# An expert stage with a split down projection: three fp32r products in place of one fp32 product

## The chip, the cores and the metric
The kernel runs on one core of a Trainium2 chip. The metric is the device time of one execution in microseconds, lower is better. Three executions of the kernel before took 4443.94 to 4456.86 us, median 4456.19.

## The reference, cut to what matters
Two transformer blocks in float32. The changed part is the expert stage of the first block (1024 tokens of width 1024, 32 experts of inner width 256, the two best experts of the best group for each token):

```python
def expert_block(args):
    xb, e = args                                    # 128 rows of tokens, one expert
    hb = jax.nn.silu(xb @ w_gate[e]) * (xb @ w_up[e])   # 1024 -> 256
    return hb @ w_down[e]                               # 256 -> 1024

out = lax.map(expert_block, (buf.reshape(n_blocks, MOE_BLOCK, d), block_expert))
```

Only `hb @ w_down[e]` is computed in another way by the change.

## The kernel before, in words
The program is a row of stages, each with its own tiles and semaphores: input layers, attention, output layers with the router's logits, `mixture` (the expert stage, L799 to L1235), `middle_layers`, `delta`, a second attention and the closing layers. Only `mixture` is touched.

`mixture` first ranks the tokens (VectorE, TensorE), then works through one block of 128 token rows for each of the 32 experts (n = 0 to 31), and then through pairs of overflow blocks (n = 32, 33, ...) for experts that got more than 128 rows; how many pairs run is decided on the chip (`if_pair_used`). There is no planner: each engine has an order written out by hand, and semaphores tie them together.

For block n:
- SyncE loads the expert's gate and up weights (`load_gate_up`, 2 MB, ring of GR = 3 tiles `wgu`, free again when `low_weights` has read them) and down weights (`load_down`, 1 MB, ring of DR = 5 tiles `wd`, free again when TensorE's `down` is done with them). All loads are in one queue, in the order of L891 to L904.
- GpSimd gathers the block's 128 rows (`gather`, L908, ring of XR = 3 tiles `xb`).
- TensorE transposes the rows (`turn_x`, 8 of 128x128); ScalarE copies the result rounded to fp32r (`high_x`), VectorE subtracts to get the rest (`low_x`).
- The same for the weights: ScalarE writes `w_hi` in eight pieces of 512 (`high_weights`, L1085), VectorE `w_lo` in eight (`low_weights`, L945).
- TensorE forms gate and up as 8 x 3 products of the parts in fp32r (`gate_up`: hi with hi, hi with lo, lo with hi); ScalarE applies silu (`act_silu`), VectorE multiplies (`gated`), TensorE transposes the result (`turn_hid`, 2), ScalarE copies it to `hidT` in plain fp32 (`copy_hid`, L1098).
- TensorE's `down` (L1188) multiplies `hidT` with `wd` in fp32: 2 halves x 2 products of 128x512. ScalarE and VectorE copy one half each out of PSUM (`copy_out`), ScalarE issues the store (`store`, L1110), for which it waits for both halves.

Orders inside the loop over n: TensorE `turn_x(n+2)`, `turn_hid(n)`, `gate_up(n+1)`, `down(n)`. ScalarE `copy_hid(n)`, `high_x(n+2)`, first half of `high_weights(n+2)`, `act_silu(n+1)`, second half, `copy_out(n)`, `store(n)`. VectorE `low_x(n+2)`, first half of `low_weights(n+2)`, `gated(n+1)`, second half, `copy_out(n)`.

## Time and profile before
| | |
|---|---|
| median of three executions | 4456.19 us |
| profiled execution, span | 4450.7 us |
| its time outside the span | not told apart; the median lies 5.5 us above the span |
| TensorE busy | 4122.3 us, 93% |
| VectorE, ScalarE, GpSimd busy | 47%, 45%, 25% |
| expert stage | about 854 to 1262 us, its loop of 32 experts from 914 to 1228 us |
| period in the loop | 10.00 us an expert |

The engines' names in the rows: PE is TensorE (PEld its weight loads), DVE VectorE, ACT ScalarE, POOL GpSimd, SP SyncE; a q behind one is its queue that issues DMAs. L12 is line 12 of the kernel. `out<-in` names the tiles. An fp32 product stands in the trace as two records. What lies in brackets at the end of a row is the idle time of the engine before it and what ended it.

### The profile page before, as it was taken

How to read it: one execution, taken by the hardware profiler on the slowest of the kernel's cores; microseconds unless marked ns; L12 is line 12 of the kernel's file. 1: busy time of each engine (PE TensorE's matmuls, PEld its weight loads, DVE VectorE, ACT ScalarE, POOL GpSimd, SP SyncE). 2: the span in 40 equal slices, each digit the busy share in tenths (PEclk: the TensorE clock that was granted, in tenths of full speed). 3: DMA queues.
4: the chain of work that ended last, by engine and by line, in shares of the span. 5: the costliest groups of instructions: out<-in, count | busy, mean ns of one | idle time of the engine just before them, and what ended most of it. 6: DMA issues, size and time to landing. Idle time of an engine off the chain costs nothing. (4 is left out here: it accounts for less than half of the span.)

```text
span 4450.7 us, 58568 instructions
## 1 busy us (share of the span) xinstructions
PE 4122.3 (93%) x22855; PEld 3506.4 (79%) x22855; DVE 2081.2 (47%) x3441; ACT 2007.9 (45%) x3337; POOL 1113.5 (25%) x596
## 2 busy tenths in 40 slices
PE   8989998789959999997999997697999999999998
PEld 6879997667647777876999997597888768888886
DVE  4358773377743233304566658675234224000353
ACT  5258765257655554324555555465323233111232
POOL 0034430010032232112324234221641112222342
PEclk9999998799979999998999998898999999999999
DMA  3744215489963222222112111112653114222343
GB/s 124 254 119 105 48 39 210 168 348 420 393 209 105 95 90 76 86 80 90 35 44 58 35 56 51 63 39 82 230 174 115 65 52 147 67 76 71 130 147 102
DMA packets 299811, 544.94 MB, mean 122 GB/s; under 512 B 81763, under 2 KB 172771, under 8 KB 288483
## 3 DMA queue, kind: packets, MB, share of 16 engines
q1 hardware_dynamic: 281612, 475.08, 32.0%
q10 hardware_dynamic: 10720, 39.85, 2.3%
q0 software_dynamic: 7200, 26.22, 1.5%
q8 instruction: 184, 3.01, 0.3%
q14 instruction: 95, 0.78, 0.1%
HBM read 399.06 MB, written 142.02 MB: 122 GB/s over the span
## 5 line engine op out<-in xcount | busy, mean ns | idle before, releaser
L3281 POOL TENSOR_TENSOR end_w_lo<-end_w_raw,end_w_hi 128x1024 fp32r<-128x1024 f32 x144 | 353.5, 2463 | 837.0 <-ACT end_w_hi L3470 836.9
L3713 PE MATMUL end_ps<-end_xT_hi,end_w_hi 128*128 128x512 f32 (+1 forms) x896 | 344.8, 385 | 4.9 <-POOL end_w_lo L3281 2.5
L3713 PE MATMUL end_ps<-end_xT_lo,end_w_hi 128*128 128x512 f32 (+1 forms) x896 | 343.0, 383 | 0.0
L3713 PE MATMUL end_ps<-end_xT_hi,end_w_lo 128*128 128x512 f32 (+1 forms) x896 | 342.9, 383 | 0.0
L3470 ACT ACTIVATE end_w_hi<-end_w_raw 128x1024 fp32r<-128x1024 f32 x144 | 150.1, 1054 | 269.1 <-PE end_ps L3713 135.5
L2626 POOL TENSOR_TENSOR mid_w_lo<-mid_w_raw,mid_w_hi 128x1024 fp32r<-128x1024 f32 (+1 forms) x64 | 152.9, 2395 | 406.6 <-ACT mid_w_hi L2814 406.6
L2984 PE MATMUL mid_ps<-mid_w_hi,mid_xT_hi 128*128 128x512 f32 x576 | 229.3, 398 | 1.7 <-DVE mid_xT_lo L2688 1.7
L3442 DVE TENSOR_TENSOR end_rows<-end_rows,end_ps 128x512 f32<-128x512 f32 x44 | 30.2, 687 | 417.6 <-PE end_ps L3713 417.6
L2984 PE MATMUL mid_ps<-mid_w_hi,mid_xT_lo 128*128 128x512 f32 x576 | 225.0, 391 | 0.0
L2984 PE MATMUL mid_ps<-mid_w_lo,mid_xT_hi 128*128 128x512 f32 x576 | 224.9, 391 | 0.0
L3713 PE MATMUL end_ps<-end_w_hi,end_xT_hi 128*128 128x512 f32 x544 | 214.4, 394 | 0.0
L3713 PE MATMUL end_ps<-end_w_hi,end_xT_lo 128*128 128x512 f32 x544 | 212.1, 390 | 0.0
L3713 PE MATMUL end_ps<-end_w_lo,end_xT_hi 128*128 128x512 f32 x544 | 211.7, 389 | 0.0
L3713 PEld LDWEIGHTS end_ps<-end_xT_hi,end_w_hi 128*128 128x128 f32 x896 | 169.6, 189 | 38.2 <-POOL end_w_lo L3281 3.3
L3713 PEld LDWEIGHTS end_ps<-end_xT_lo,end_w_hi 128*128 128x128 f32 x896 | 169.6, 189 | 32.5
L3713 PEld LDWEIGHTS end_ps<-end_xT_hi,end_w_lo 128*128 128x128 f32 x896 | 169.7, 189 | 32.3
L1824 PE MATMUL delta_ps<-delta_invT,delta_L 128*128 128x128 f32 x1536 | 193.5, 283 | 0.0
L1824 PEld LDWEIGHTS delta_ps<-delta_invT,delta_L 128*128 128x128 f32 x1536 | 187.9, 200 | 1.4 <-ACT delta_invT L1743 0.7
L950 DVE SCALAR_TENSOR_TENSOR moe_w_lo<-moe_wgu,moe_gcol,moe_w_hi 128x512 fp32r<-128x512 f32 x272 | 185.4, 744 | 7.7 <-ACT moe_w_hi L1090 7.7
L336 ACT ACTIVATE att_pT_hi<-att_pT_ps 128x512 fp32r<-128x512 f32 x256 | 139.1, 596 | 99.8 <-PE att_pT_ps L36 99.7
L1829 PE MATMUL delta_ps<-delta_inv,delta_Z 128*128 128x128 f32 x1536 | 182.9, 275 | 0.7 <-ACT delta_Z L1746 0.7
L1829 PEld LDWEIGHTS delta_ps<-delta_inv,delta_Z 128*128 128x128 f32 x1536 | 177.0, 192 | 0.9 <-ACT delta_Z L1746 0.9
(577 smaller groups left out, 11026.9 us busy)
## 6 DMA issues: line engine op xcount, KB each, us to landing
moe_wgu<-in_w_gate_up SPq DMA_DIRECT2D x34, 2048.0 KB, 12.2
moe_wd<-in_w_down SPq DMA_DIRECT2D x34, 1024.0 KB, 14.6
mid_w_raw<-in_w_in SPq DMA_DIRECT2D x60, 512.0 KB, 4.1
end_w_raw<-in_w_ffn_in SPq DMA_DIRECT2D x88, 256.0 KB, 3.2
end_w_raw<-in_w_ffn_out SPq DMA_DIRECT2D x44, 512.0 KB, 3.7
expert_rows<-moe_out ACTq DMA_DIRECT2D x34, 512.0 KB, 11.3
in_tail<-mid_y SPq DMA_DIRECT2D x56, 256.0 KB, 2.2
qkvT<-mid_conv SPq DMA_DIRECT2D x24, 512.0 KB, 4.4
```

The lines of the kernel that those rows point to most:

```text
L336: act.activation(pT_hi[:, m % 2, at, u * P:(u + 1) * P], pT_ps[:, at], ACT.Copy).then_inc(hi_p, 1)
L950: dve.scalar_tensor_tensor(out=w_lo[:, n % 2, k], in0=wgu[:, n % GR, k], scalar=gcol[:, k:k + 1], in1=w_hi[:, n % 2, k].bitcast(F32), op0= ...
L1824: ins = pe.matmul(bank(half_bank[b])[:, m], L[:, w % 2, 4 * b + m], invT[:, 4 * b + m], start=True, stop=True)
L1829: ins = pe.matmul(bank(full_bank[b])[:, m], Z[:, 4 * b + m], inv[:, w % 2, 4 * b + m], start=True, stop=True)
L2626: pool.tensor_tensor(w_lo[:, c % 2, 2 * q:2 * q + 2, 0:wid], w_raw[:, 2 * q:2 * q + 2, 0:wid], w_hi[:, c % 2, 2 * q:2 * q + 2, 0:wid].bitc ...
L2984: ins = pe.matmul(o_, lhsT, rhs, start=(k == 0 and part == 0), stop=(k == KC - 1 and part == 2))
L3281: pool.tensor_tensor(halves(w_lo, piece), w_raw[:, 2 * q:2 * q + 2], halves(w_hi, piece).bitcast(F32), ALU.subtract).then_inc(w_split, 1)
L3442: dve.tensor_tensor(rows[:, slot], rows[:, slot], bank, ALU.mult).then_inc(bank_out[G % 4], 1)
L3470: act.activation(halves(w_hi, piece), w_raw[:, 2 * q:2 * q + 2], ACT.Copy).then_inc(w_hi_set, 1)
L3713: ins = pe.matmul(o_, lhsT, rhs, start=(k == 0 and part == 0), stop=(k == KC - 1 and part == 2))
```

## The change
The down projection becomes three fp32r products like gate and up. ScalarE rounds the down weights into `wd_hi` (`high_down`, one instruction of 2048 elements a partition, two tiles), GpSimd subtracts into `wd_lo` (`low_down`, one instruction of the same size, one tile), `hidT` is kept as `hidT_hi` (ScalarE) and `hidT_lo` (VectorE, `low_hidden`). `wd` has two tiles in place of five and comes free when `low_down` is done. The gathers of GpSimd run five blocks ahead, each behind a `low_down`. The order of the loads on SyncE's queue changes with it.

```diff
--- before.py
+++ after.py
@@ -803,7 +803,7 @@
     KC, F = w_gate_up.shape[2], w_gate_up.shape[4]
     K, FC = KC * P, F // P
     blocks, more = NE + OV, OV // 2
-    GR, DR, XR = 3, 5, 3
+    GR, DR, XR = 3, 2, 3
     RUNS = ((0,), tuple(range(1, more)))
     with Stage(nc, name) as st:
         lg = st.sb("lg", [P, NT, NG])
@@ -832,7 +832,9 @@
         w_hi, w_lo = (st.sb(n, [P, 2, KC, 2 * F], F32R) for n in ("w_hi", "w_lo"))
         wd = st.sb("wd", [P, DR, FC, K])
         silu, hid = st.sb("silu", [P, 2, F]), st.sb("hid", [P, 2, F])
-        hidT = st.sb("hidT", [P, 2, FC, P])
+        wd_hi = st.sb("wd_hi", [P, 2, FC, K], F32R)
+        wd_lo = st.sb("wd_lo", [P, FC, K], F32R)
+        hidT_hi, hidT_lo = (st.sb(n, [P, 2, FC, P], F32R) for n in ("hidT_hi", "hidT_lo"))
         x_ps = st.ps("x_ps", [P, KC, P])
         gu_ps = st.ps("gu_ps", [P, 2, 2 * F])
         hid_ps = st.ps("hid_ps", [P, 4, P])
@@ -849,6 +851,7 @@
         picked_slots, listed, idx_set = st.sem("picked_slots"), st.sem("listed"), st.sem("idx_set")
         gu_in, down_in, stored = st.sems_of("gu_in", GR), st.sems_of("down_in", DR), st.sems_of("stored", 2)
         x_hi, x_lo, w_hi_set, w_split = (st.sem(s) for s in ("x_hi", "x_lo", "w_hi_set", "w_split"))
+        wd_hi_set, wd_split, hidT_split = (st.sem(s) for s in ("wd_hi_set", "wd_split", "hidT_split"))
         x_turned, gu_done, silu_done, hid_set, hid_turned, hidT_set, down_done, out_act, out_dve = (
             st.sem(s) for s in ("x_turned", "gu_done", "silu_done", "hid_set", "hid_turned", "hidT_set", "down_done", "out_act", "out_dve"))
 
@@ -872,7 +875,7 @@
 
                 def load_down(n, e):
                     if n >= DR:
-                        sp.wait_ge(down_done, n - DR + 1)
+                        sp.wait_ge(wd_split, n - DR + 1)
                     sp.dma_start(wd[:, n % DR], w_down[e].rearrange("e p k n -> p (e k) n")).then_inc(down_in[n % DR], 16)
 
                 def load_pair(i):
@@ -890,13 +893,12 @@
                     sp.dma_start(gcol[:], column(gain)).then_inc(turn_in, 16)
                 for n in range(GR):
                     load_gate_up(n, slice(n, n + 1))
+                    if n < DR:
+                        load_down(n, slice(n, n + 1))
+                for n in range(DR, NE):
+                    if GR <= n + 1 < NE:
+                        load_gate_up(n + 1, slice(n + 1, n + 2))
                     load_down(n, slice(n, n + 1))
-                for n in range(GR, DR):
-                    load_down(n, slice(n, n + 1))
-                for n in range(GR, NE):
-                    load_gate_up(n, slice(n, n + 1))
-                    if n >= DR:
-                        load_down(n, slice(n, n + 1))
                 sp.wait_ge(chosen, 1)
                 for run in RUNS:
                     with if_pair_used(sp, kept, run[0]):
@@ -910,14 +912,27 @@
                         pool.wait_ge(x_turned, n - XR + 1)
                     pool.indirect_dma_start(xb[:, n % XR], None, xn_rows, bass.IndirectOffsetOnAxis(idx[:, n:n + 1], 0)).then_inc(x_in[n % XR], 16)
 
+                def low_down(n):
+                    pool.wait_ge(wd_hi_set, n + 1)
+                    if n:
+                        pool.wait_ge(down_done, n)
+                    pool.tensor_tensor(wd_lo[:], wd[:, n % DR], wd_hi[:, n % 2].bitcast(F32), ALU.subtract).then_inc(wd_split, 1)
+
                 pool.wait_ge(idx_set, 1)
+                for n in range(5):
+                    gather(n)
                 for n in range(NE):
-                    gather(n)
+                    low_down(n)
+                    if n + 5 < NE:
+                        gather(n + 5)
                 pool.wait_ge(chosen, 1)
                 for run in RUNS:
                     with if_pair_used(pool, kept, run[0]):
-                        for n in range(NE + 2 * run[0], NE + 2 * run[-1] + 2):
-                            gather(n)
+                        for i in run:
+                            for n in (NE + 2 * i, NE + 2 * i + 1):
+                                gather(n)
+                            for n in (NE + 2 * i, NE + 2 * i + 1):
+                                low_down(n)
 
             @block.vector
             def _(dve):
@@ -955,6 +970,12 @@
                     if n >= 2:
                         dve.wait_ge(hid_turned, n - 1)
                     dve.tensor_tensor(hid[:, n % 2], silu[:, n % 2], gu_ps[:, n % 2, F:], ALU.mult).then_inc(hid_set, 1)
+
+                def low_hidden(n):
+                    dve.wait_ge(hidT_set, n + 1)
+                    if n >= 2:
+                        dve.wait_ge(down_done, n - 1)
+                    dve.tensor_tensor(hidT_lo[:, n % 2], hid_ps[:, 0:FC], hidT_hi[:, n % 2].bitcast(F32), ALU.subtract).then_inc(hidT_split, 1)
 
                 def copy_out(n):
                     dve.wait_ge(down_done, n + 1)
@@ -1052,6 +1073,7 @@
                 low_x(1)
                 gated(0)
                 for n in range(NE):
+                    low_hidden(n)
                     if n + 2 < NE:
                         low_x(n + 2)
                         low_weights(n + 2, range(KC // 2))
@@ -1071,7 +1093,9 @@
                             low_weights(n + 1, range(KC))
                             gated(n)
                             gated(n + 1)
+                            low_hidden(n)
                             copy_out(n)
+                            low_hidden(n + 1)
                             copy_out(n + 1)
 
             @block.scalar
@@ -1099,7 +1123,13 @@
                     act.wait_ge(hid_turned, n + 1)
                     if n >= 2:
                         act.wait_ge(down_done, n - 1)
-                    act.activation(hidT[:, n % 2], hid_ps[:, 0:FC], ACT.Copy).then_inc(hidT_set, 1)
+                    act.activation(hidT_hi[:, n % 2], hid_ps[:, 0:FC], ACT.Copy).then_inc(hidT_set, 1)
+
+                def high_down(n):
+                    act.wait_ge(down_in[n % DR], 16 * (n // DR + 1))
+                    if n >= 2:
+                        act.wait_ge(down_done, n - 1)
+                    act.activation(wd_hi[:, n % 2], wd[:, n % DR], ACT.Copy).then_inc(wd_hi_set, 1)
 
                 def copy_out(n):
                     act.wait_ge(down_done, n + 1)
@@ -1122,6 +1152,7 @@
                 high_weights(1, range(KC))
                 high_x(0)
                 high_x(1)
+                high_down(0)
                 act_silu(0)
                 for n in range(NE):
                     copy_hid(n)
@@ -1132,6 +1163,8 @@
                         act_silu(n + 1)
                     if n + 2 < NE:
                         high_weights(n + 2, range(KC // 2, KC))
+                    if n + 1 < NE:
+                        high_down(n + 1)
                     copy_out(n)
                     store(n)
                 for u in range(2):
@@ -1145,6 +1178,8 @@
                             high_weights(n, range(KC))
                             high_x(n + 1)
                             high_weights(n + 1, range(KC))
+                            high_down(n)
+                            high_down(n + 1)
                             act_silu(n)
                             act_silu(n + 1)
                             copy_hid(n)
@@ -1180,21 +1215,23 @@
                 def turn_hid(n):
                     pe.wait_ge(hid_set, n + 1)
                     if n:
-                        pe.wait_ge(hidT_set, n)
+                        pe.wait_ge(hidT_split, n)
                     for k in range(FC):
                         ins = turn(pe, hid_ps[:, k], hid[:, n % 2, k * P:(k + 1) * P], ident)
                     ins.then_inc(hid_turned, 1)
 
                 def down(n):
-                    pe.wait_ge(hidT_set, n + 1)
-                    pe.wait_ge(down_in[n % DR], 16 * (n // DR + 1))
+                    pe.wait_ge(hidT_split, n + 1)
+                    pe.wait_ge(wd_split, n + 1)
                     if n:
                         pe.wait_ge(out_act, n)
                         pe.wait_ge(out_dve, n)
                     for h in range(2):
+                        at = slice(h * BANK, (h + 1) * BANK)
                         for k in range(FC):
-                            ins = pe.matmul(out_ps[:, h], hidT[:, n % 2, k], wd[:, n % DR, k, h * BANK:(h + 1) * BANK],
-                                            start=(k == 0), stop=(k == FC - 1))
+                            for part, (xx, ww) in enumerate(((hidT_hi, wd_hi[:, n % 2]), (hidT_hi, wd_lo), (hidT_lo, wd_hi[:, n % 2]))):
+                                ins = pe.matmul(out_ps[:, h], xx[:, n % 2, k], ww[:, k, at], start=(k == 0 and part == 0),
+                                                stop=(k == FC - 1 and part == 2))
                     ins.then_inc(down_done, 1)
 
                 pe.wait_ge(picked, 1)
```

## Rows read from the trace of the kernel before
**Rows 1.** Busy time by stretch: length, PE, PEld, DVE, ACT, POOL, PEclk, DMA share, GB/s.
```profile
1190.00:1200.00 10.00, 10.00 (x43) 7.07 (x42) 7.70 (x12) 7.17 (x12) 0.93 (x1) 1.00 1.03 428
1000.00:1190.00 190.00, 190.00 (x799) 134.28 (x798) 145.09 (x210) 136.31 (x228) 17.71 (x19) 1.00 1.01 420
```
**Rows 2.** Timeline of TensorE over one expert: start us, us, engine, line, tiles.
```profile
1003.24 1.04 PE L36 MATMUL moe_x_ps<-moe_ident,moe_xb 128*128 128x128 f32 x8
...
1004.25 0.48 PE L1176 MATMUL moe_gu_ps<-moe_w_hi,moe_xT_hi 128*128 128x512 f32 x1
...
1009.81 3.59 PE L1196 MATMUL moe_out_ps<-moe_wd,moe_hidT 128*128 128x512 f32 x8
...
1013.24 1.04 PE L36 MATMUL moe_x_ps<-moe_ident,moe_xb 128*128 128x128 f32 x8
```
**Rows 3.** DMA issues on the page: count, KB each, median us to landing.
```profile
moe_wgu<-in_w_gate_up SPq DMA_DIRECT2D x34, 2048.0 KB, 12.2
moe_wd<-in_w_down SPq DMA_DIRECT2D x34, 1024.0 KB, 14.6
```
**Rows 4.** Timeline of ScalarE and VectorE over the same expert.
```profile
1003.44 0.60 ACT L1108 ACTIVATE moe_out<-moe_out_ps 128x512 f32<-128x512 f32 x1 [0.60 <-PE moe_out_ps L1196]
1003.75 0.68 DVE L963 COPY moe_out<-moe_out_ps 128x512 f32<-128x512 f32 x1
...
1004.52 0.33 ACTq L1113 DMA_DIRECT2D expert_rows<-moe_out  x1
...
1004.95 0.38 ACT L1102 ACTIVATE moe_hidT<-moe_hid_ps 128x256 f32<-128x256 f32 x1 [0.92 <-PE moe_hid_ps L36]
...
1005.23 1.02 ACT L1083 ACTIVATE moe_xT_hi<-moe_x_ps 128x1024 fp32r<-128x1024 f32 x1
...
1006.14 2.56 ACT L1090 ACTIVATE moe_w_hi<-moe_wgu,moe_gcol 128x512 fp32r<-128x512 f32 x4
...
1006.29 1.22 DVE L943 TENSOR_TENSOR moe_xT_lo<-moe_x_ps,moe_xT_hi 128x1024 fp32r<-128x1024 f32 x1 [1.85 <-ACT moe_xT_hi L1083]
...
1007.43 2.73 DVE L950 SCALAR_TENSOR_TENSOR moe_w_lo<-moe_wgu,moe_gcol,moe_w_hi 128x512 fp32r<-128x512 f32 x4
...
1010.00 0.38 ACT L1096 ACTIVATE moe_silu<-moe_gu_ps 128x256 f32<-128x256 f32 x1 [1.31 <-PE moe_gu_ps L1176]
...
1010.28 2.55 ACT L1090 ACTIVATE moe_w_hi<-moe_wgu,moe_gcol 128x512 fp32r<-128x512 f32 x4
1010.42 0.42 DVE L957 TENSOR_TENSOR moe_hid<-moe_silu,moe_gu_ps 128x256 f32<-128x256 f32 x1 [0.26 <-ACT moe_silu L1096]
...
1011.10 2.74 DVE L950 SCALAR_TENSOR_TENSOR moe_w_lo<-moe_wgu,moe_gcol,moe_w_hi 128x512 fp32r<-128x512 f32 x4 [0.26 <-ACT moe_w_hi L1090]
```
**Rows 5.** Groups by line: ScalarE with 2048 elements, busy us, mean ns, idle.
```profile
L1708 ACT ACTIVATE delta_EGB<-delta_GB 128x2048 f32<-128x2048 f32 x8 | 15.2, 1902 | 0.0
```
**Rows 6.** Timeline of GpSimd, then of VectorE, in the stage after the experts.
```profile
1278.60 4.63 POOL L2626 TENSOR_TENSOR mid_w_lo<-mid_w_raw,mid_w_hi 128x1024 fp32r<-128x1024 f32 x2
...
1297.48 2.81 POOL L2626 TENSOR_TENSOR mid_w_lo<-mid_w_raw,mid_w_hi 128x1024 fp32r<-128x1024 f32 x1 [2.50 <-ACT mid_w_hi L2814]
...
1281.68 2.65 DVE L2668 SCALAR_TENSOR_TENSOR mid_conv<-mid_raw,gates,mid_conv 128x1024 f32<-128x1024 f32 x1 [22.02 <-DMA mid_raw<-expert_rows,dest]
1284.36 1.28 DVE L2672 SCALAR_TENSOR_TENSOR mid_conv<-mid_raw,gates,mid_conv 128x1024 f32<-128x1024 f32 x1
...
1298.34 1.22 DVE L2688 TENSOR_TENSOR mid_xT_lo<-mid_ps,mid_xT_hi 128x1024 fp32r<-128x1024 f32 x1 [0.26 <-ACT mid_xT_hi L2835]
```
**Rows 7.** Timeline of VectorE and GpSimd in the closing layers.
```profile
4333.02 1.28 DVE L3351 TENSOR_TENSOR end_xT_lo<-end_ring,end_xT_hi 128x512 fp32r<-128x512 f32 x2
...
4334.02 2.54 POOL L3281 TENSOR_TENSOR end_w_lo<-end_w_raw,end_w_hi 128x1024 fp32r<-128x1024 f32 x1 [2.00 <-ACT end_w_hi L3470]
...
4334.22 2.88 DVE L3351 TENSOR_TENSOR end_xT_lo<-end_ring,end_xT_hi 128x512 fp32r<-128x512 f32 x1
```
**Rows 8.** Timeline of TensorE at the last of the 32 experts.
```profile
1224.21 3.70 PE L1196 MATMUL moe_out_ps<-moe_wd,moe_hidT 128*128 128x512 f32 x8 [1.46 <-ACT moe_hidT L1102]
```

## Prediction
> **What bounds the kernel now.** The changed stage is a pipeline of one expert after the other. I read the busy time by stretch first. For 190 us TensorE has no gap (190.00 of 190.00, clock at its full level of 2.4 GHz), VectorE is busy 145.09/19 = 7.64 us an expert and ScalarE 136.31/19 = 7.17; but the DMA share is 1.01 too, at 420 GB/s [rows 1]. So two resources are full at once. The timeline of one expert shows how TensorE fills its 10.00 us: transposes 1003.24 to 1004.25 (1.01), 24 gate/up products 1004.25 to 1009.81 (5.56), the down projection 1009.81 to 1013.24 (3.43) [rows 2]. The down projection's four fp32 products stand as 8 records, 3.43/8 = 0.43 us each; a split product of the same shape takes 5.56/24 = 0.23.
>
> DMA moves per expert 2048 + 1024 KB of weights [rows 3], 512 KB gathered and 512 KB stored (128 rows of 4 KB each): 4.19 MB, which at 10.00 us is the 419 GB/s seen. The most in a busy stretch is 428 [rows 1], so its floor is 4.19/0.428 = 9.8 us an expert.
>
> The other engines' order is what the change strains. Take as 0 the end of VectorE's `copy_out` (1003.75 + 0.68 = 1004.43) and read the rest against it [rows 4]: ScalarE stores at 0.1, `copy_hid` starts at 0.52 and `high_x` ends at 1.82, the first `high_weights` half ends at 4.27, then silu, 1.3 us late because it waits for gate/up. After silu's start s: second half to s+2.83. VectorE: `low_x`, then `low_weights` 3.00 to 5.73, `gated`, second half 2.74 long, `copy_out`.
>
> **The change part by part.**
> TensorE: 12 split products at 0.23 (2.73 us) for 3.43: 0.70 less, 9.30 an expert. Over 32 experts at most 22 us, and only if nothing else stands above 9.30. DMA already does, at 9.8. The Trainium skill ("DMA: Bandwidth & Descriptors", Where 436 GB/s comes from) gives a ceiling of 435 GB/s, by which the floor would be an estimated 9.64; the trace stays under it with 428.
>
> ScalarE: `high_down`, 2048 elements from SBUF, 1.90 us [rows 5]. It stands behind the second `high_weights` half, ahead of `copy_out`, store and the next `copy_hid`. ScalarE then has 7.17 + 1.90 = 9.07 us of work: no bound alone.
>
> VectorE: `low_hidden` 0.42 (as `gated`, the same 256 elements, one input in PSUM [rows 4]), in a place where it waits for `high_x` anyway; cost nothing while that wait (1004.43 to 1006.29) stands. Total 8.06 us.
>
> GpSimd: `low_down`, 2048 elements of a subtraction. Two such of 1024 in a row took 4.63 us [rows 6]; one instruction of 2048 has one start fewer, so 4.55 to 4.63, and I take 4.6. It was idle but for one gather an expert, 17.71/19 = 0.93 us [rows 1], so the work itself is covered. What is not: both its inputs lie in SBUF, and so do those of VectorE's `low_weights` (`wgu`, `w_hi`). A VectorE operation with two SBUF inputs, 1.28 us when alone, took 2.65 when it started at 1281.68 while the subtraction on GpSimd ran to 1283.23; 1.55 until that end and then 1.10, so it waited for the end. A VectorE operation with one input in PSUM (1298.34) kept its 1.22 beside GpSimd [rows 6]. And who goes first [rows 7]: VectorE has two subtractions back to back (4333.02 to 4334.30), GpSimd's starts at 4334.02, and the third of VectorE, issued at 4334.22, takes 2.88 instead of 0.68: GpSimd gets in at the first boundary and holds to its end at 4336.56. The Trainium skill says the same as a rule ("SBUF — State Buffer", Who interferes with whom): the shared port pair is an exclusive lock for a whole instruction, taken also by a VectorE instruction with two SBUF inputs against a GpSimd one that reads SBUF. It speaks against this change, and this trace agrees (2.65 against 1.28; 2.88 against 0.68).
>
> So GpSimd's 4.6 and VectorE's 8 x 0.68 = 5.4 us exclude each other: 10.0 us an expert before anything else, and VectorE's other work fits beside GpSimd only where the order puts it there. Now one expert's schedule.
> *Period after one in which the subtraction is already over.* `low_weights` 3.00 to 5.73, `gated` to 6.1, second half 6.0 to 8.7, `copy_out` to 9.35. ScalarE: silu no longer waits for TensorE (it has 9.30 of work and gets ahead), s = 4.2; second half to 7.0, `high_down` to 8.85. GpSimd starts at 8.9, right behind `low_weights`: period 9.35, and it ends at 13.5, that is 4.15 into the next.
> *The next.* First half blocked from 3.00 to 4.15, ends 6.76; `gated` 7.1; the second half's four start at 7.03, 7.70, 8.37, 9.04. `high_down` ends at 8.85 as before, GpSimd asks at 8.9, gets in at 9.1 and holds to 13.65; the fourth ends at 14.25, `copy_out` at 14.85. Period 14.85, and GpSimd was done 1.2 us before its end: the first case again.
> They alternate, 12.1 us on average. TensorE (9.30) fits with 2.8 us an expert to spare, in idle stretches of 1.3 to 2.5 us: waits for `wd_split` at the down projection (it starts at 4.15 in the long period), for the last `low_weights`, and for `gated`. DMA at 12.1 us needs 347 GB/s and is no bound.
>
> Experts 2 to 31 are split inside the loop: 29 periods run from the first to the last `copy_out` with such work. The first is a long one (GpSimd's second subtraction lies at its start), so 15 x 14.85 + 14 x 9.35 = 353.7 us for 290.0: +63.7.
>
> The edges. Start: ScalarE's first `copy_out` ends at s + 4.65 + 0.60 = s + 5.3, where VectorE's ended at s + 4.4 (1010.00 to 1014.43), +0.9. `low_down(0)` needs `high_down(0)`, which lies behind `high_x(1)` on ScalarE; both are done before gate/up of expert 1 ends, nothing. End of the loop: `wd_lo` has one buffer, so the last subtraction waits for the down projection before it: 2.9 (down projection of expert 30) + 4.6 + 2.7 and 0.3 of hand-overs = 10.5 us from the last full period to the end of the 32 experts. Now it is 13.5: the products end at 1224.21 + 3.70 = 1227.9 [rows 8], and the last full period ends 21 periods after 1004.43, at 1214.4. That is -3.0. The overflow pair (34 loads for 32 experts, so one pair runs [rows 3]): two `high_down` stand ahead of both silus, 3.8, and the second subtraction between the down projections, partly behind `low_weights` of the pair: +2 (0 to +8).
> Sum: 63.7 + 0.9 - 3.0 + 2 = 63.6, +64. The span is 4450.7, the median 5.5 above it; I add to the median: 4456 + 64 = 4520.
>
> The queues that move. SP: down loads wait for `wd_split` and stand between gate/up loads, so gate/up n+4 goes out only when `low_down` of n is done, some 6 us later than now. It has two periods (over 20 us) before its first use, and lands in 12.2 [rows 3] at full load; at 12.1 us a period the load is lighter. Down weights have about as long. Nothing. If periods were 9.8 this slack would be thin. GpSimd's queue: `gather` n+5 stands behind `low_down` n, 5 us later than now, with two periods to go before its transposes: nothing.
>
> **The rivals.**
> A. *GpSimd gets in once every period* (chance 0.12). If GpSimd asks 0.9 us earlier, or `low_weights` runs as much later, the short period is cut too: 9.35 + 4.6 = 13.95 each, +115, 4570. Against it: 8.9 against the last start at 8.0. A TensorE clock that falls in the idle stretches would cost in the same direction.
> B. *GpSimd waits for a pause of VectorE* (0.15). Then only the first half is delayed: 7.03 + 2.7 + 0.6 = 10.35 a period, 29 x 0.35 = +10, with the edges' +4 it is +14: 4470. For: long streams of `low_weights`; against: [rows 7].
> C. *No exclusion in this form* (0.15): `low_weights` has a per-partition scalar, and PSUM and buffers differ. Then the loop over two experts, silu to the end of `high_down` 4.65, subtraction with hand-over 4.7, down, transposes, gate/up to the next silu 2.73 + 1.01 + 5.56 + 0.19 = 9.49, gives 18.84/2 = 9.4, TensorE 9.30, and DMA stands last at 9.8: 29 x -0.2 = -6, less depth of prefetch and edges +4: 4454, no change. Against: L2668 is the same operation with the same kind of scalar [rows 6].
> D. *TensorE is the bound and takes its gain* (0.03): 9.30 a period, -20, 4436. It needs 451 GB/s, which no busy stretch here shows.
>
> **How the numbers follow.** Forecast 0.55, A 0.12, B 0.15, C 0.15, D 0.03. The forecast's own range is 4495 to 4550 (a subtraction of 4.3 to 5 us, long periods in 12 to 20 of 29). The range over cases goes from 4468 (B in) to 4578 (A in) and leaves out C and D. About 13 us (0.3%) is what a measurement tells from no change: slower 0.80 (forecast, A, most of B), same 0.16, faster 0.04.
>
> **What would show it.** In the changed profile: VectorE's `low_weights` with single instructions of some 5 us beside a mean of 0.74 now; `moe_wd_lo` about 4.6 us each, 34 times; `copy_out` of VectorE at distances that alternate near 9.4 and 14.9; TensorE busy below 80% in the stage; DMA near 350 GB/s; `moe_out_ps` products 12 x 0.23 an expert. I am wrong if the periods are even at 10 us or less (C), or if `low_weights` keeps its 0.74; wrong in size if every period is cut or none is.

## The result and the profile after

The changed kernel takes 4495.94 us (median of 4 runs, 4480.08 to 4498.65), the kernel before 4453.92 beside it: +42.0 us, ratio 1.009 [1.0071, 1.011]. The forecast was 4520. The sign holds and the whole time has two thirds of the forecast's size, but the loop, where the forecast stood, has only +24.6 us for +63.7. The profiled execution is the one of 4498.65 us, its span 4496.9.

I divided both traces at the ends of VectorE's `copy_out` of experts 0, 29 and 31 and of the second expert of the pair (us; sums over many rows):

| stretch | before | after | forecast | measured |
|---|---|---|---|---|
| stage start to `copy_out`(0) | 69.9 | 69.8 | +0.9 | -0.1 |
| 29 periods of the loop | 290.0 | 314.6 | +63.7 | +24.6 |
| tail, experts 30 and 31 | 14.2 | 17.9 | -3.0 | +3.7 |
| overflow pair | 31.0 | 38.3 | +2 | +7.3 |
| end of the stage | 8.5 | 7.6 | 0 | -0.9 |

That is +34.5 in the stage. The other 11.7 of the spans' 46.2 lie in stages that the change doesn't touch (+5.2 ahead of it, +6.5 behind it). Over all profiled kernels of this study these scatter by 12 us ahead of the stage (847.9 to 859.8) and by 25 behind it (3178.8 to 3204.2), whatever was changed in it. So for the small effects below I read the stage's own stretches, and a time only as a whole.

The grouped lines of the kernel after (count, then busy time and mean ns) show the two engines that share the work. `low_weights` means 902 ns where [rows 4] has four in 2.73; the new subtraction 4.8 us:
```profile
L965 DVE SCALAR_TENSOR_TENSOR moe_w_lo<-moe_wgu,moe_gcol,moe_w_hi 128x512 fp32r<-128x512 f32 x272 | 229.1, 902 | 0.3 <-ACT moe_w_hi L1114 0.3
L919 POOL TENSOR_TENSOR moe_wd_lo<-moe_wd,moe_wd_hi 128x2048 fp32r<-128x2048 f32 x34 | 163.7, 4815 | 178.7 <-ACT moe_wd_hi L1132 172.3
```
The windows (length, busy time of PE, PEld, DVE, ACT, POOL, granted clock, DMA share, GB/s) answer to [rows 1]. There are two regimes: from 1000 to 1070 us TensorE is busy 83% and DMA moves 349 GB/s; from 1090 to 1200 it is 96% and 419.
```profile
1000.00:1070.00 70.00, 57.87 (x271) 45.06 (x270) 61.45 (x70) 50.68 (x76) 34.98 (x12) 1.00 0.89 349
1090.00:1200.00 110.00, 105.22 (x507) 84.96 (x506) 94.32 (x133) 96.16 (x144) 68.80 (x22) 1.00 1.01 419
```
VectorE's timeline in the first regime (start, duration) answers to [rows 4]. The `COPY` ends at 1002.04, 1016.67 and 1025.97: periods of 14.63 and 9.30. The long one holds four `low_weights` of 7.08 us together, the short one four of 2.73:
```profile
1001.36 0.68 DVE L984 COPY moe_out<-moe_out_ps 128x512 f32<-128x512 f32 x1
...
1005.04 3.70 DVE L965 SCALAR_TENSOR_TENSOR moe_w_lo<-moe_wgu,moe_gcol,moe_w_hi 128x512 fp32r<-128x512 f32 x4
1008.66 0.41 DVE L972 TENSOR_TENSOR moe_hid<-moe_silu,moe_gu_ps 128x256 f32<-128x256 f32 x1
1008.99 7.08 DVE L965 SCALAR_TENSOR_TENSOR moe_w_lo<-moe_wgu,moe_gcol,moe_w_hi 128x512 fp32r<-128x512 f32 x4
1015.99 0.68 DVE L984 COPY moe_out<-moe_out_ps 128x512 f32<-128x512 f32 x1
...
1022.63 2.73 DVE L965 SCALAR_TENSOR_TENSOR moe_w_lo<-moe_wgu,moe_gcol,moe_w_hi 128x512 fp32r<-128x512 f32 x4
1025.29 0.68 DVE L984 COPY moe_out<-moe_out_ps 128x512 f32<-128x512 f32 x1
```
GpSimd's timeline beside it: its subtractions start 8.86 after the first `copy_out` and again right behind the second half in the short period, as forecast:
```profile
1010.90 4.61 POOL L919 TENSOR_TENSOR moe_wd_lo<-moe_wd,moe_wd_hi 128x2048 fp32r<-128x2048 f32 x1 [3.33 <-ACT moe_wd_hi L1132]
...
1025.53 4.59 POOL L919 TENSOR_TENSOR moe_wd_lo<-moe_wd,moe_wd_hi 128x2048 fp32r<-128x2048 f32 x1 [8.64 <-ACT moe_wd_hi L1132]
```
What was not forecast: the alternation lasts for 12 periods only (15.38, then 9.30 and 14.62 in turn), the 13th is 10.27, and the other 16 are 10.00 each, the period of before. Where it changes, ScalarE's timeline reads:
```profile
1073.19 0.58 ACT L1138 ACTIVATE moe_out<-moe_out_ps 128x512 f32<-128x512 f32 x1
1073.89 0.33 ACTq L1143 DMA_DIRECT2D expert_rows<-moe_out  x1
1074.60 0.38 ACT L1126 ACTIVATE moe_hidT_hi<-moe_hid_ps 128x256 fp32r<-128x256 f32 x1 [0.83 <-DVE moe_out L984]
...
1080.95 1.91 ACT L1132 ACTIVATE moe_wd_hi<-moe_wd 128x2048 fp32r<-128x2048 f32 x1
```
`copy_out` had ended at 1073.81. `copy_hid` starts 0.79 behind it, where it is 0.51 to 0.52 in the other periods, so `high_down` ends at 9.05 and not at 8.78. GpSimd asks at 9.13, and VectorE's last `low_weights` has started at 8.94 (the views of VectorE and GpSimd):
```profile
1077.07 3.42 DVE L965 SCALAR_TENSOR_TENSOR moe_w_lo<-moe_wgu,moe_gcol,moe_w_hi 128x512 fp32r<-128x512 f32 x4
...
1080.75 2.72 DVE L965 SCALAR_TENSOR_TENSOR moe_w_lo<-moe_wgu,moe_gcol,moe_w_hi 128x512 fp32r<-128x512 f32 x4
1083.40 0.67 DVE L984 COPY moe_out<-moe_out_ps 128x512 f32<-128x512 f32 x1
```
```profile
1082.94 5.01 POOL L919 TENSOR_TENSOR moe_wd_lo<-moe_wd,moe_wd_hi 128x2048 fp32r<-128x2048 f32 x1 [3.61 <-ACT moe_wd_hi L1132]
```
Nothing of VectorE's is cut; GpSimd's record is 5.01 in place of 4.6, since it waits 0.4 for VectorE's last one to end. It then ends 3.88 into the next period, not 4.15. There the last `low_weights` starts at 8.66, and GpSimd's usual 8.86 is behind that: the even pattern holds itself. In the alternation the same 8.86 stands against 8.94 in the long period. A margin of 0.08 us decides between 14.63/9.30 and 10.00. (DMA is as full in the even pattern, 1.01 at 419 GB/s, but e1 and e5 below show periods of 9.87, so it is close to the bound and not the bound.)

Last, the tail. TensorE's timeline at expert 31, and the window behind it:
```profile
1255.81 0.76 PE L1233 MATMUL moe_out_ps<-moe_wd_hi,moe_hidT_hi 128*128 128x512 f32 x1 [4.53 <-POOL moe_wd_lo L919]
1256.37 0.63 PE L1233 MATMUL moe_out_ps<-moe_wd_lo,moe_hidT_hi 128*128 128x512 f32 x1
1256.80 0.63 PE L1233 MATMUL moe_out_ps<-moe_wd_hi,moe_hidT_lo 128*128 128x512 f32 x1
```
```profile
1256.00:1261.00 5.00, 5.00 (x12) 3.57 (x12) 0.00 (x0) 0.00 (x0) 1.74 (x2) 0.50 0.99 389
```
TensorE waits 4.53 us for the single `wd_lo`, and then works at a granted clock of 0.50 (1.2 of 2.4 GHz): the products follow each other at 0.43 instead of 0.23, 2.4 us on twelve.

The pair has the same wait once more. ScalarE's and TensorE's timelines:
```profile
1268.65 1.02 ACT L1107 ACTIVATE moe_xT_hi<-moe_x_ps 128x1024 fp32r<-128x1024 f32 x1 [6.76 <-DMA expert_rows<-moe_out]
```
```profile
1294.94 0.47 PE L1233 MATMUL moe_out_ps<-moe_wd_hi,moe_hidT_hi 128*128 128x512 f32 x1 [4.53 <-POOL moe_wd_lo L919]
```
From `copy_out` 31 to 32 it takes 28.9 us for 25.7 before; ScalarE's wait for the last store is 3.0 longer (6.76 for 3.77). From 32 to 33 it takes 9.3 for 5.4: TensorE waits 4.53 for the second subtraction, which can start only when the down projection before it is done. In the window behind it (1295 to 1300) the granted clock is 0.66.

### The profile page after: what moved, and what is told of

It is laid out like the page before. It is cut to its first block and busy times, and to the rows that moved or that the text cites. A ratio compares the mean times of both kernels' runs of the same rounds, so it can differ in the third digit from the quotient of the medians.

```text
span 4496.9 us, 59039 instructions
## 1 busy us (share of the span) xinstructions
PE 4115.1 (92%) x22991; PEld 3533.3 (79%) x22991; DVE 2139.2 (48%) x3475; ACT 2062.5 (46%) x3371; POOL 1283.4 (29%) x630
## 5 line engine op out<-in xcount | busy, mean ns | idle before, releaser
L965 DVE SCALAR_TENSOR_TENSOR moe_w_lo<-moe_wgu,moe_gcol,moe_w_hi 128x512 fp32r<-128x512 f32 x272 | 229.1, 902 | 0.3 <-ACT moe_w_hi L1114 0.3
L919 POOL TENSOR_TENSOR moe_wd_lo<-moe_wd,moe_wd_hi 128x2048 fp32r<-128x2048 f32 x34 | 163.7, 4815 | 178.7 <-ACT moe_wd_hi L1132 172.3
L3750 PEld LDWEIGHTS end_ps<-end_xT_hi,end_w_hi 128*128 128x128 f32 x896 | 169.7, 189 | 38.3 <-POOL end_w_lo L3318 3.3
```

The costliest lines, as they stand in the source:

```text
L919: pool.tensor_tensor(wd_lo[:], wd[:, n % DR], wd_hi[:, n % 2].bitcast(F32), ALU.subtract).then_inc(wd_split, 1)
L965: dve.scalar_tensor_tensor(out=w_lo[:, n % 2, k], in0=wgu[:, n % GR, k], scalar=gcol[:, k:k + 1], in1=w_hi[:, n % 2, k].bitcast(F32), op0= ...
L3750: ins = pe.matmul(o_, lhsT, rhs, start=(k == 0 and part == 0), stop=(k == KC - 1 and part == 2))
```

## The experiments

Theory: GpSimd's subtraction and VectorE's `low_weights` exclude each other while both read SBUF, and the period follows from which of them gets the pause. Diffs are against the changed kernel. Medians are of 4 to 10 runs, the ratios against the kernel before on the same chip. Loop, tail and pair are the stretches of the table.

**e1: the same order, hardly any subtraction.** Only 16 of the 1024 columns are subtracted (the rest of `wd_lo` stays zero).
```diff
-  pool.tensor_tensor(wd_lo[:], wd[:, n % DR], wd_hi[:, n % 2]..., ALU.subtract)
+  pool.tensor_tensor(wd_lo[:, :, 0:16], wd[:, n % DR, :, 0:16], wd_hi[:, n % 2, :, 0:16]..., ALU.subtract)
```


> GpSimd's subtraction is cut to 32 of 2048 elements a partition (the rest of wd_lo stays zero, so this part of the product is left out); every wait and order stays. Theory (GpSimd and VectorE exclude each other when both read two SBUF inputs): no low_weights instruction is longer than 0.8 us, no alternation, the period falls to 9.8 us, where DMA stands, and the time to about 4450. Rival (the shallow ring of down weights, or the longer queues of ScalarE and SyncE, cause the loss): periods stay near what they are, the time near 4490.

4450.32 us, ratio 0.9992 [0.9981, 1.0003]. `low_weights` means 745 ns over its 272, and the loop takes 282.5. Its windows:
```profile
930.00:1010.00 80.00, 80.00 (x399) 67.24 (x399) 68.59 (x106) 76.22 (x114) 9.64 (x16) 1.00 1.01 423
1110.00:1190.00 80.00, 76.40 (x370) 62.55 (x370) 63.94 (x97) 71.58 (x105) 7.74 (x14) 1.00 1.01 423
```
First TensorE is the bound: periods of 9.30 to 9.33 nine times, with weights that were loaded ahead. Then DMA is, until the last period: 9.87 most often (9.67 to 10.9), TensorE with gaps, 4.19 MB in 9.87 = 425 GB/s, and ScalarE waits for `wgu` in 7 of the 8 experts of the second window. So rivals D and C are both real and hidden under the exclusion. Without it the loop gains 7.5 us, and the pair (36.7 for 31.0) gives most of it back.

**e2: GpSimd as long, but only writing.** Three memsets of `wd_lo` in place of the subtraction (the low part of the down weights is zero).
```diff
-  pool.tensor_tensor(wd_lo[:], ..., ALU.subtract).then_inc(wd_split, 1)
+  for i in range(2):
+      pool.memset(wd_lo[:].bitcast(F32), 0.0).then_inc(cleared, 1)
+      pool.wait_ge(cleared, 2 * n + i + 1)
+  pool.memset(wd_lo[:].bitcast(F32), 0.0).then_inc(wd_split, 1)
```


> GpSimd's subtraction is replaced by three fills of wd_lo one behind the other (the subtraction is left out), which keep GpSimd busy for about as long (4 to 5.5 us) but read nothing from SBUF. Theory (exclusion by what is read): VectorE's low_weights keep 0.74 us, periods 9.8 to 10, time about 4450 to 4458. Rival 1 (any GpSimd work blocks VectorE): same long instructions as in the changed kernel, 4480 or more. Rival 2 (wd_lo is just late for TensorE): periods above 10 without long VectorE instructions.

4466.91, ratio 1.0031 [1.0021, 1.004]. GpSimd's and VectorE's timelines overlap and neither is slower (115 `low_weights` start beside a memset; the mean of all is 745 ns):
```profile
1004.93 3.68 POOL L920 MEMSET moe_wd_lo<- 128x2048 f32 x2 [3.75 <-ACT moe_wd_hi L1135]
1008.67 1.81 POOL L922 MEMSET moe_wd_lo<- 128x2048 f32 x1
```
```profile
1008.29 2.73 DVE L968 SCALAR_TENSOR_TENSOR moe_w_lo<-moe_wgu,moe_gcol,moe_w_hi 128x512 fp32r<-128x512 f32 x4
```
So it is GpSimd's reading that excludes, not its being busy or its writing. The time is 9 us over what I expected: the loop is 289.5 (periods of 9.93 and 10.05: with 5.5 us on GpSimd the loop over two experts would stand above DMA; this is argued, not shown), and tail and pair are 20.3 and 41.3. I had left the edges out.

**e11: one input on GpSimd.** Two copies of `wd` into `wd_lo` (`wd_lo` then holds the whole weights and not what rounding left).
```diff
-  pool.tensor_tensor(wd_lo[:], ..., ALU.subtract).then_inc(wd_split, 1)
+  pool.tensor_copy(wd_lo[:], wd[:, n % DR]).then_inc(cleared, 1)
+  pool.wait_ge(cleared, n + 1)
+  pool.tensor_copy(wd_lo[:], wd[:, n % DR]).then_inc(wd_split, 1)
```


> The changed kernel with GpSimd's subtraction replaced by two copies of the down weights in a row (so the small part of the product is wrong), one SBUF input each, together about 4.6 us. Theory (what excludes VectorE is that GpSimd reads SBUF, whatever the number of inputs): single low_weights instructions of 2 to 5 us return and periods are uneven, 4470 to 4500. Rival (only GpSimd operations with two inputs exclude): low_weights keep 0.74 us, periods of 10 us or less.

4463.95, ratio 1.0036 [1.002, 1.0052]; loop 285.6. My numbers for the theory are missed: no single `low_weights` lasts over 1.08 us, and the time is below 4470. The grouped line of VectorE, then one case in GpSimd's and VectorE's timelines:
```profile
L967 DVE SCALAR_TENSOR_TENSOR moe_w_lo<-moe_wgu,moe_gcol,moe_w_hi 128x512 fp32r<-128x512 f32 x272 | 188.5, 753 | 5.1 <-ACT moe_w_hi L1116 4.2
```
```profile
1108.08 1.90 POOL L921 CAST moe_wd_lo<-moe_wd 128x2048 fp32r<-128x2048 f32 x1
```
```profile
1109.47 3.04 DVE L967 SCALAR_TENSOR_TENSOR moe_w_lo<-moe_wgu,moe_gcol,moe_w_hi 128x512 fp32r<-128x512 f32 x4
1112.76 2.73 DVE L967 SCALAR_TENSOR_TENSOR moe_w_lo<-moe_wgu,moe_gcol,moe_w_hi 128x512 fp32r<-128x512 f32 x4
```
25 `low_weights` start beside a copy. 22 of them end 0.54 us after GpSimd's end, whatever their length (0.74 to 1.08 us); the other three started in a copy's last 0.2 us and keep 0.75. Beside e2's memsets none got longer. So one input read from SBUF is enough to exclude. It costs little (753 ns) since two copies last 3.8 us, not 4.6, and are nearly over when VectorE comes.

**e4: GpSimd asks before VectorE's last two.** Two of the eight `high_weights` go behind `high_down`.
```diff
-  high_weights(n + 2, range(KC // 2, KC))
+  high_weights(n + 2, range(KC // 2, KC - 2))
   if n + 1 < NE:
       high_down(n + 1)
+  if n + 2 < NE:
+      high_weights(n + 2, range(KC - 2, KC))
```


> The changed kernel with high_down two low pieces earlier in ScalarE's order (ahead of the last two high_weights), so GpSimd asks 1.2 us earlier. Theory: GpSimd gets in between VectorE's second-half instructions in every period, each is 9.3 + 4.6 = 13.9 us, 29 x 3.9 = +113, with the edges 4570 to 4580. Rival (an earlier wd_lo helps TensorE): faster than the changed kernel.

4583.45, ratio 1.0296 [1.0279, 1.0313]. Every period is now cut, 14.01 each, loop 406.8: rival A, priced 13.95 in the prediction. In GpSimd's and VectorE's timelines it is one blocked instruction, which ends 0.54 us after GpSimd's end at 1021.59:
```profile
1017.02 4.57 POOL L919 TENSOR_TENSOR moe_wd_lo<-moe_wd,moe_wd_hi 128x2048 fp32r<-128x2048 f32 x1 [8.06 <-ACT moe_wd_hi L1132]
```
```profile
1017.58 4.55 DVE L965 SCALAR_TENSOR_TENSOR moe_w_lo<-moe_wgu,moe_gcol,moe_w_hi 128x512 fp32r<-128x512 f32 x1 [0.82 <-ACT moe_w_hi L1114]
```

**e3: GpSimd asks later, by work that is added.** A ScalarE copy of 256 elements (0.41 us) into an unused buffer stands ahead of `high_down`. (ScalarE also waits for `chosen` once, ahead of `high_down(0)`; the stretch up to `copy_out`(0) takes 69.7 us, 69.9 before.)
```diff
   def high_down(n):
       ...
+      act.activation(cmpo[:, ...], wd[:, n % DR, 0, ...], ACT.Copy)
       act.activation(wd_hi[:, n % 2], wd[:, n % DR], ACT.Copy).then_inc(wd_hi_set, 1)
```


> The changed kernel with one idle copy of 256 elements (0.28 us) on ScalarE ahead of each high_down. Theory (two stable patterns, chosen by whether GpSimd asks before or after VectorE's last low_weights has started; 0.28 us puts it after): periods of 10.0 us from the start, none of 14.6, loop 290 us as before the change, time about 4465 although work was added. Rival (the switch to 10.0 us comes from something else, DMA or the clock): periods of 14.6 and 9.3 as in the changed kernel, 4495 or slower.

4470.38, ratio 1.0036 [1.0024, 1.0047]: some 25 us faster than the changed kernel with more work in it, 22.9 of them in the loop. It is even from the start (11.33, then 10.00; one of 10.18), loop 291.7. Timelines of GpSimd and VectorE: GpSimd asks at 1023.95, 9.17 behind the `copy_out` that ended at 1014.78, and VectorE's last is under way; the period is 10.00.
```profile
1023.95 4.71 POOL L919 TENSOR_TENSOR moe_wd_lo<-moe_wd,moe_wd_hi 128x2048 fp32r<-128x2048 f32 x1 [3.91 <-ACT moe_wd_hi L1133]
```
```profile
1014.11 0.67 DVE L984 COPY moe_out<-moe_out_ps 128x512 f32<-128x512 f32 x1
...
1017.77 3.42 DVE L965 SCALAR_TENSOR_TENSOR moe_w_lo<-moe_wgu,moe_gcol,moe_w_hi 128x512 fp32r<-128x512 f32 x4
...
1021.46 2.73 DVE L965 SCALAR_TENSOR_TENSOR moe_w_lo<-moe_wgu,moe_gcol,moe_w_hi 128x512 fp32r<-128x512 f32 x4
1024.11 0.67 DVE L984 COPY moe_out<-moe_out_ps 128x512 f32<-128x512 f32 x1
```

**e12: GpSimd asks 0.43 us earlier.** `high_down` copies 1536 of 2048 elements (1.48 us for 1.91; the rest of `wd_hi` stays zero, so the split is coarser there).
```diff
+  pool.memset(wd_hi[:].bitcast(F32), 0.0).then_inc(cleared, 1)   # once, before the loop
-  act.activation(wd_hi[:, n % 2], wd[:, n % DR], ACT.Copy)
+  act.activation(wd_hi[:, n % 2, :, 0:768], wd[:, n % DR, :, 0:768], ACT.Copy)
```


> The changed kernel with high_down over 1536 of the 2048 elements (the high part of the rest is zero, the low part takes it all), 0.45 us shorter, so GpSimd asks about 8.4 us after copy_out in place of 8.86. Theory: that is after the last low_weights start of a short period (7.95) and before that of an even one (8.66), so 14.6 and 9.3 alternate over all 29 periods and the even pattern can't be entered: loop 290 + 59 to 64 us, time 4515 to 4525, slower although ScalarE does less. Rival (the switch to even periods comes with time, from DMA or the store queue): even periods from the middle on as in the changed kernel, 4480 to 4500.

4513.42, ratio 1.0143 [1.0126, 1.016]; loop 341.5. Shorter work, and 24 us slower than the changed kernel beside it on the same chip (changed_again, 4489.52), the loop 26.9. In the long periods GpSimd asks at 8.43 and VectorE's last starts at 8.64: the margin is 0.21, not the 0.5 that 8.94 would give, for an earlier ask also ends earlier in the next period (so 14.34, not 14.62). The late `copy_hid` comes at the same 13th period (idle 1.21 ahead of `hidT_lo`, 0.93 else) and shifts the ask to 8.71, behind 8.65: one period of 9.99. In the next the last starts at 8.67 and GpSimd asks at 8.43 again, so the alternation of 14.34 and 9.30 comes back at once. GpSimd's timeline: it had to wait once (5.16) and not again.
```profile
1067.29 4.73 POOL L919 TENSOR_TENSOR moe_wd_lo<-moe_wd,moe_wd_hi 128x2048 fp32r<-128x2048 f32 x1 [8.21 <-ACT moe_wd_hi L1134]
...
1076.88 5.16 POOL L919 TENSOR_TENSOR moe_wd_lo<-moe_wd,moe_wd_hi 128x2048 fp32r<-128x2048 f32 x1 [3.47 <-ACT moe_wd_hi L1134]
```

**changed_again: does the switch come at the same place?** No edit.

> The changed kernel as it is, once more. Theory (a late store issue of some 0.28 us in a long period ends the alternation for good): copy_out distances of 14.6 and 9.3 up to one long period in which copy_hid starts about 0.8 us after copy_out in place of 0.52, and 10.0 from there on; in which expert that comes may differ from the first profile, and each pair of uneven periods before it costs 3.9 us. The two runs so far near 4496 and the one at 4480 would differ by four pairs. Rival: the change of pattern always comes at the same expert or falls back later.

4489.52, ratio 1.0091 [1.0074, 1.0108]; loop 314.7. The same 13th period, the same 0.28 (ScalarE's timeline: the issue of the store, then `copy_hid` 0.43 behind it, and 0.70 at the switch):
```profile
1059.18 0.33 ACTq L1143 DMA_DIRECT2D expert_rows<-moe_out  x1
1059.61 0.38 ACT L1126 ACTIVATE moe_hidT_hi<-moe_hid_ps 128x256 fp32r<-128x256 f32 x1 [5.88 <-DVE moe_out L984]
...
1068.48 0.33 ACTq L1143 DMA_DIRECT2D expert_rows<-moe_out  x1
1069.18 0.39 ACT L1126 ACTIVATE moe_hidT_hi<-moe_hid_ps 128x256 fp32r<-128x256 f32 x1 [0.82 <-DVE moe_out L984]
```
So it belongs to the program, not to chance. Within the 29 periods `copy_hid` is late by 0.27 to 0.29 once: behind the store of expert 12 in all kernels with the changed kernel's instructions in ScalarE's loop (e8 and e12 too), of 17 in e3, e9, e10 and in e4 (each with something more in ScalarE's loop), and of 7 in the kernel before and in e5 (no `high_down`). It isn't the only delay of this kind. In the changed kernel `copy_hid` is late by 0.28 behind the store of expert 30 too, and the step behind `high_x` by 0.28 at expert 6; in e3 steps of ScalarE are late by 0.25 to 0.29 at experts 5, 11, 17, 22 and 28, each at another instruction. In e3 that is about every sixth expert. It tells only where the instruction that is held up decides who asks first. The place goes with ScalarE's program; the cause was not tried.

**e8: the fp32 down projection back, the split kept.** Four products with `hidT_hi` and `wd_hi` in fp32 (the low parts are computed and not used).
```diff
-  for part, (xx, ww) in enumerate(((hidT_hi, wd_hi[:, n % 2]), (hidT_hi, wd_lo), (hidT_lo, wd_hi[:, n % 2]))):
-      ins = pe.matmul(out_ps[:, h], xx[:, n % 2, k], ww[:, k, at], ...)
+  ins = pe.matmul(out_ps[:, h], hidT_hi[:, n % 2, k].bitcast(F32), wd_hi[:, n % 2, k, at].bitcast(F32), ...)
```


> The changed kernel with TensorE's down projection as one fp32 product again (of the rounded parts, the two small products are left out); ScalarE, VectorE, GpSimd and SyncE work as in the changed kernel. Theory (TensorE's 0.70 us an expert is worth nothing beside the exclusion): the time of the changed kernel within its spread, 4480 to 4505. Rival (the saving is worth its 20 us, hidden under a larger loss): 4510 to 4520.

4463.05, ratio 1.0027 [1.0014, 1.004], below both of the ranges that I expected (4480 to 4505, 4510 to 4520). The window over 190 us:
```profile
1000.00:1190.00 190.00, 190.00 (x800) 134.07 (x799) 162.63 (x229) 168.16 (x249) 113.12 (x37) 1.00 1.01 421
```
TensorE is full again and the loop takes 291.3. The faster products bring not nothing but a loss: with the slow ones silu waits for gate/up once more (in 13 of 27 experts, 2.9 us in all), ScalarE runs less far ahead, and GpSimd asks at 9.25 in the second period and still at 8.95 in the last. That is always behind VectorE's last start at 8.67, and the even pattern stands from the first periods (11.03, then 10.01).

**e6: the subtraction in eight pieces of 256.**
```diff
-  pool.tensor_tensor(wd_lo[:], ..., ALU.subtract).then_inc(wd_split, 1)
+  for i in range(8):
+      at = slice(i % 4 * 256, (i % 4 + 1) * 256)
+      ins = pool.tensor_tensor(wd_lo[:, i // 4, at], wd[:, n % DR, i // 4, at], wd_hi[:, n % 2, i // 4, at]..., ALU.subtract)
+  ins.then_inc(wd_split, 1)
```


> The changed kernel with GpSimd's subtraction in eight instructions of 256 elements. Theory (the exclusion is held per instruction): no low_weights longer than about 1.5 us, the periods of 14.6 and 9.3 are gone, and the sum of both engines' subtractions stands: 10.0 to 10.5 us a period, 4465 to 4485. Rival (exclusion is not per instruction but for the whole run of GpSimd): the same alternation, 4495.

4492.14, ratio 1.0093 [1.0074, 1.0112]; loop 314.0, no better. No `low_weights` lasts over 1.23 us, but the two engines now take turns piece by piece, 94 of the 272 end 0.55 behind a piece, and the mean of both goes up (grouped lines):
```profile
L968 DVE SCALAR_TENSOR_TENSOR moe_w_lo<-moe_wgu,moe_gcol,moe_w_hi 128x512 fp32r<-128x512 f32 x272 | 223.5, 882 | 0.3 <-ACT moe_w_hi L1117 0.3
L921 POOL TENSOR_TENSOR moe_wd_lo<-moe_wd,moe_wd_hi 128x256 fp32r<-128x256 f32 x272 | 222.9, 854 | 122.0 <-ACT moe_wd_hi L1135 100.2
```
Eight pieces are 6.8 us on GpSimd for 4.6: 165 of the 272 take 0.72 to 0.74 us, which makes 5.8 to 5.9 for eight without any wait, and the rest is turns; the periods are 10.1 to 11.8, 10.8 on average. The theory's numbers for it (10.0 to 10.5 a period, 4465 to 4485) were too low: I had counted neither the start of each piece nor that every turn costs both sides.

**e5: the ring alone.** All of the split is undone, two down weights in flight stay.
```diff
-  sp.wait_ge(wd_split, n - DR + 1)
+  sp.wait_ge(down_done, n - DR + 1)
   ...
-  for part, (xx, ww) in enumerate(...): ...
+  ins = pe.matmul(out_ps[:, h], hidT[:, n % 2, k], wd[:, n % DR, k, ...], ...)
```


> The kernel before with two down weight tiles in place of five and the changed order of the loads, a tile free when its down projection is done; nothing else. Theory: the ring is no part of the loss, periods 10.0 us, 4450 to 4460. Rival (gate/up loads now go out about 10 us later, behind the waiting down load, with some 12.6 us to their first use, where they took 12 to 15 at full DMA load): periods of 10.2 to 10.8, 4460 to 4476.

4455.25, ratio 1.0017 [1.0007, 1.0026]. The loop takes 290.9 (mostly periods of 9.83 to 9.92, with three of 10.87 to 11.29 among them, which I didn't follow further): two in flight cost it 0.9. The pair takes 38.0 for 31.0. ScalarE's timeline shows where:
```profile
1222.68 0.33 ACTq L1112 DMA_DIRECT2D expert_rows<-moe_out  x1
1232.96 1.02 ACT L1082 ACTIVATE moe_xT_hi<-moe_x_ps 128x1024 fp32r<-128x1024 f32 x1 [10.46 <-DMA expert_rows<-moe_out]
```
The store of expert 31 lands 10.3 us after its issue, and ScalarE waits for it ahead of the pair. In the kernel before the same took 3.6 (1228.72 to 1232.31). The pair's last loads are issued at 1217.8 and 1222.0 here, at 1204.0 and 1204.5 there: with a short ring they run beside the last store. That is the +7 of the pair in this kernel. In the changed kernel the same wait is 6.76 us and not 10.46, so it is only 3.0 of the 7.3 there.

**e9: e3 with `high_down` behind silu in the pair.** The order becomes silu, `high_down`, silu, `high_down`.
```diff
-  high_down(n)
-  high_down(n + 1)
   act_silu(n)
+  high_down(n)
   act_silu(n + 1)
+  high_down(n + 1)
```


> The kernel with the 0.28 us copy ahead of high_down, and in the overflow pair each silu ahead of its high_down. Theory (in the pair, two high_down of 1.9 us stand ahead of the silus): the pair takes 41.0 us there and falls by about 4, the time from 4470 to about 4466. Rival (the pair is held by GpSimd's subtraction between the down projections): no change within 1 us.

4464.24, ratio 1.0033 [1.0021, 1.0046]. The pair takes 41.5, 41.0 in e3: the order isn't its cost. The 6 us between the medians aren't in the pair.

**e10: e3 without the wait for the stores ahead of the pair.** 
```diff
-  for u in range(2):
-      act.wait_ge(stored[u], 16 * (NE // 2))
```


> The kernel with the 0.28 us copy ahead of high_down, without ScalarE's wait for the last stores of the 32 experts ahead of the overflow pair (each tile keeps its own wait). Theory (with the shallow ring the pair's loads go out beside the last store, which lands 10 us after its issue in place of 3.6, and ScalarE waits for that): from the 32nd to the 34th copy_out 41 us falls to 33 to 36, the time from 4470 to 4463 to 4466. Rival (the pair is held by its own loads): less than 2 us.

4471.69, ratio 1.0043 [1.0026, 1.006]. The pair goes from 41.0 to 37.4, 3.6 us where I expected 5 to 8. Most of what is left above 31.0 stands between its two `copy_out`, 10.2 us for 5.4 before: TensorE waits 4.53 there for the second subtraction (at 1263.32), as in the changed kernel, and then works at a granted clock of 0.50. The whole time doesn't follow, since the stages behind took 3204.2 in its profiled run, 3189.9 in e3's.

## Why the prediction was right in sign and too high in size

The exclusion and the two periods were right, and how long they would alternate was wrong. That the whole time comes as near as two thirds of the forecast's size is in part luck: the loop brought +24.6 us for +63.7, but the tail and the pair brought +11.0 for my -1.0, and 11.7 came from stages that the change doesn't touch. Also, the forecast's own range, 4495 to 4550, was worked out for long periods in 12 to 20 of 29; the time lies at its lower end with 7.

- *GpSimd's 4.6 and VectorE's 5.4 us exclude each other.* Right, and shown from both sides: e1 takes the subtraction away, e2 its reads, e4 lets it cut in every period. A blocked `low_weights` ends 0.54 to 0.56 us after GpSimd's end (29 in the kernel after, 30 in e4, 94 in e6, 22 in e11). This is what the Trainium skill says ("SBUF — State Buffer", Who interferes with whom): a VectorE instruction with two SBUF inputs contends with a GpSimd instruction that reads SBUF, and not with one that only writes. The traces agree on both halves (`low_weights` of 5.08 us beside the subtraction, a mean of 745 ns beside e2's memsets).
- *Periods of 14.85 and 9.35.* Right while they last: 14.63 and 9.30.
- *They alternate, through 29 periods.* This is the step that failed. I followed one cycle until it closed, and took that for the only one. A second closes too: where GpSimd asks just after VectorE's last `low_weights` has started, it waits for its end, ends 4.59 - 0.71 = 3.88 into the next period, and there the last starts early enough to be ahead again. The period is 3.88 + 6.12 = 10.00. With 28 alternating periods behind the first the loop would be 15.38 + 14 x 14.62 + 14 x 9.30 = 350.3, +60 for the forecast's +63.7; the switch took 36 of it. e12, which can't stay even, shows the loop at 341.5 and 4513 us.
- *The warning stood in the numbers.* I had written that GpSimd asks at 8.9 and that the fourth starts at 9.04, and called the winner sure. 0.14 us (0.08 measured) isn't sure against a delay of 0.28 such as ScalarE shows once in the trace of before (its store at expert 7). Nor is it a matter of chance: it switched in the same period in both traces.
- *Rival B, GpSimd waits for a pause: 10.35 a period.* The mechanism is what the last 16 periods do. I had priced it with GpSimd's end at 4.15, which is the alternation's; when GpSimd waits it is 3.88, and 10.35 - 0.27 = 10.08 would have stood beside the 10.00 measured. And I took it for another rule of the chip, where it is the same rule from another start. Its edges stood at +4 where the forecast's own sum has -0.1; no run shows a reason for the difference.
- *Rivals C and D.* Both bounds are there in e1 (9.87 by DMA, 9.30 by TensorE), under the exclusion.
- *Start, +0.9.* Measured -0.1; within what the fill scatters (69.4 to 70.9 over the kernels that keep it).
- *Tail, -3.0.* Wrong, +3.7: last subtraction and down projection follow each other as I had it, but the last full period is where I took 10.5 from; I left out that down(30) too waits for its subtraction, which ends 3.88 after `copy_out` 29 (7.66 from `copy_out` 29 to 30), and the low granted clock behind the idle 4.53, 2.4 us.
- *Pair, +2 (0 to +8).* +7.3, in the bounds. That the two `high_down` stand ahead of both silus costs nothing (e9). The second subtraction between the down projections, which I had named, is 4.0 of it together with the low clock behind it, and isn't hidden behind `low_weights` as I took part of it to be. Some 3.0 are the longer wait for the last store. e5 has that wait with the shorter ring alone, where late loads run beside the store. The prediction only said that the loads' slack was two periods, which is true in the loop and not at its end.
- *DMA near 350 GB/s, TensorE below 80%.* 349 and 83% in the alternation, 419 and 96% after it.
- Open: what holds ScalarE up by 0.28 us, and why one of the 4 runs after took 4480.08.

No version here beats the kernel before. The best that the split could bring is the DMA period of e1, 9.87 for 10.00, 4 us over the loop, and the edges take more. And most periods of e5, which has no split, are 9.83 to 9.92 too, so even this isn't shown to be the split's gain.

## What to carry to other kernels

Before work goes to an idle GpSimd, list VectorE's instructions that read two operands from SBUF. Their busy time and that of GpSimd work that reads SBUF add up as on one engine, so an idle GpSimd isn't free time. Where two engines exclude each other in a pipeline, carry the schedule round from each possible start (who asks first, who asks second) and see which of the patterns hold themselves; then look at the margin between ask and start, and treat one under the jitter seen in the trace as a rival. A small delay ahead of the contended operation can then be worth more than a shorter operation.

## What the runs showed of the hardware

- A delay makes it faster and a cut slower. Against the changed kernel's loop of 314.6 us: 0.41 us added on ScalarE, 291.7 (e3); 0.43 taken away, 341.5 (e12); slower products on TensorE, 291.3 (e8).
- ScalarE is held up for 0.25 to 0.29 us now and then (about every sixth expert in e3), at the same places in two executions of one program (after, changed_again) and at others where its loop has other instructions.
- GpSimd's copy of 2048 elements with one SBUF input (1.90 us) excludes VectorE like the subtraction with two (4.6); a memset of as many (1.81) doesn't.
- Small pieces don't share better: a piece of 256 takes 0.72 us at least and 854 ns on average beside VectorE, 6.8 us for what is 4.6 in one.
- DMA held 423 GB/s over 80 us with loads, gathers and stores mixed (e1). The Trainium skill ("DMA: Bandwidth & Descriptors", Where 436 GB/s comes from) says that for transfers between HBM and SBUF the HBM side binds, at about 358 for one core, and in the same note names a measured 425 for one load of 16 MB. This trace, on one core, agrees with the 425 and not with the 358.
- A store of 512 KB took 10.3 us from issue to landing when loads of 1 and 2 MB had been issued 0.7 and 4.9 us ahead of it (e5), and 3.6 when the last load was 24 us old (before).
